# A two-layer decoder step on eight cores: the norms' factor by logarithm and exponential, and engine orders planned forwards and backwards

## The diff under test

`rms_root` takes Exp(-0.5 x Ln(sum + eps)), both on ScalarE, in place of Sqrt on ScalarE and a reciprocal on VectorE. The planner now makes the order in several ways (passes from the beginning and from the end in turns, then eight rounds with random shifts of the priorities), replays each at two DMA rates, and keeps the one with the least sum of ends. Some cost figures that only the planner reads change too. The sorted lists become heaps. The forward pass is in substance the old one; the backward pass mirrors it over users in place of dependences.

```diff
+TURNS = 3
+ROUNDS = 8
...
+        ops = self.order
+        n = len(ops)
+        at = {o: i for i, o in enumerate(ops)}
+        self.deps = [[at[d] for d in o.deps] for o in ops]
+        self.users = [[] for _ in ops]
+        for i, ds in enumerate(self.deps):
+            for d in ds:
+                self.users[d].append(i)
+        self.eng = [ENGS.index(o.eng) for o in ops]
+        way = [0.0] * n
+        for i in range(n - 1, -1, -1):
+            o = ops[i]
+            own = o.cost * DMA_BYTE + DMA_LAND if o.is_dma else o.cost + LAG[o.eng]
+            way[i] = own + max([way[u] for u in self.users[i]], default=0.0)
+        best = None
+
+        def look(prio):
+            nonlocal best
+            order, end = self.forward(prio)
+            t = sum(self.replay(order, byte) for byte in DMA_BYTES)
+            if best is None or t < best[0]:
+                best = (t, order, prio)
+            return end
+
+        end = look([i * STEP - way[i] for i in range(n)])
+        for _ in range(TURNS):
+            end = look([-x for x in self.backward([-x for x in end])])
+        rng = np.random.default_rng(1)
+        for k in range(ROUNDS):
+            prio = np.array(best[2]) + rng.normal(0.0, (100.0, 300.0)[k % 2], n)
+            end = look(prio.tolist())
+            look([-x for x in self.backward([-x for x in end])])
+        for i in best[1]:
+            self.ops[ops[i].eng].append(ops[i])
...
+    def backward(self, prio):
...
+                wire = max(wire, t + DMA_LAND) + o.cost * DMA_BYTE
+                out[i] = wire + 400.0 + DMA_ISSUE[o.eng]
+                free[e] = t + DMA_ISSUE[o.eng]
+            else:
+                out[i] = free[e] = t + o.cost
+            for d in deps[i]:
+                left[d] -= 1
+                lag = 0.0 if ops[d].is_dma or eng[d] == e else LAG[ops[d].eng]
+                at[d] = max(at[d], out[i] + lag)
+                if not left[d]:
+                    _push(soon[eng[d]], (at[d], prio[d], d))
+        return out
...
+    def replay(self, order, byte):
+
+        ops, deps, eng = self.order, self.deps, self.eng
+        free = [0.0] * len(ENGS)
+        wire = 0.0
+        table = None
+        end = [0.0] * len(ops)
+        for i in order:
+            o, e = ops[i], eng[i]
+            t = free[e]
+            for d in deps[i]:
+                lag = 0.0 if ops[d].is_dma or eng[d] == e else LAG[ops[d].eng]
+                t = max(t, end[d] + lag)
+            if o.is_dma:
+                free[e] = t + DMA_ISSUE[o.eng]
+                wire = max(wire, free[e] + 400.0) + o.cost * byte
+                end[i] = wire + DMA_LAND
+            else:
+                cost = o.cost
+                if o.kind is not None and o.kind != table:
+                    cost += TABLE_SWAP
+                    table = o.kind
+                end[i] = free[e] = t + cost
+        return max(end)
...
-                        cost=passes * max(_free(out), 64) / 2.4)
+                        cost=passes * max(_free(out), 64) / 2.4 + 1.3)
...
-            kind = 'root' if func == ACT.Sqrt else 'silu' if func == ACT.Silu else None
+            kind = 'root' if func in (ACT.Ln, ACT.Exp) else 'silu' if func == ACT.Silu else None
...
             r, rk = rstdR.next()
-            aact(r[:, 0:n], pb[:, 0:n], ACT.Sqrt, [pk, 'epsb'], [rk], bias=epsb[:, 0:1])
-            dve(lambda h: h.reciprocal(out=r[:, 0:n], in_=r[:, 0:n]), [rk], [rk], 150 + 6.2 * n)
+            aact(r[:, 0:n], pb[:, 0:n], ACT.Ln, [pk, 'epsb'], [rk], bias=epsb[:, 0:1])
+            aact(r[:, 0:n], r[:, 0:n], ACT.Exp, [rk], [rk], scale=-0.5)
             return r, rk
...
-            aact(on[0:n, :], po[0:n, :], ACT.Identity, [pok, sk], [onk], bias=s[0:n, 9:10], scale=s[0:n, 8:9])
+            act(lambda h: h.activation(out=on[0:n, :], in_=po[0:n, :], func=ACT.Identity, bias=s[0:n, 9:10], scale=s[0:n, 8:9]),
+                [pok, sk], [onk], 777)
```

More of the change, by code:

```diff
@@ L28 @@
 DMA_BYTE = 1.0 / 300.0
+DMA_BYTES = (1.0 / 340.0, 1.0 / 280.0)
+DMA_LAND = 3000.0
 TABLE_SWAP = 1290.0
 STEP = 130.0
+TURNS = 3
+ROUNDS = 8
 def _count(shape):
@@ L41, in _free, with _push, _pop, _next @@
     return _count(ap.shape[1:])
[L44 to L53, removed]
+def _push(heap, item):
+    i = len(heap)
+    heap.append(item)
+    while i:
+        j = (i - 1) // 2
+        if heap[j] <= item:
+            break
+        heap[i] = heap[j]
+        i = j
+    heap[i] = item
+def _pop(heap):
+    top = heap[0]
+    item = heap.pop()
+    n = len(heap)
+    if n:
+        i = 0
+        while 2 * i + 1 < n:
+            j = 2 * i + 1
+            if j + 1 < n and heap[j + 1] < heap[j]:
+                j += 1
+            if item <= heap[j]:
+                break
+            heap[i] = heap[j]
+            i = j
+        heap[i] = item
+    return top
+def _next(free, soon, ready):
+    best = None
+    for e in range(len(free)):
+        t = free[e]
+        if not ready[e]:
+            if not soon[e]:
+                continue
+            t = max(t, soon[e][0][0])
+        if best is None or t < best[0]:
+            best = (t, e)
+    return best
 class Op:
@@ new lines, in arrange, with forward @@
+        end = look([i * STEP - way[i] for i in range(n)])
[8 more added lines that the diff above has]
+            self.ops[ops[i].eng].append(ops[i])
+    def forward(self, prio):
+        ops, users, eng = self.order, self.users, self.eng
+        n = len(ops)
+        left = [len(d) for d in self.deps]
+        at = [0.0] * n
+        soon = [[] for _ in ENGS]
+        ready = [[] for _ in ENGS]
+        free = [0.0] * len(ENGS)
@@ L165, in arrange @@
         wire = 0.0
         table = None
[L167 to L187, removed]
+        end = [0.0] * n
@@ L188, in arrange @@
+        order = []
+        for i in range(n):
+            if not left[i]:
+                _push(soon[eng[i]], (0.0, prio[i], i))
+        while len(order) < n:
+            t, e = _next(free, soon, ready)
+            while soon[e] and soon[e][0][0] <= t:
+                x = _pop(soon[e])
+                _push(ready[e], x[1:])
+            i = _pop(ready[e])[1]
+            order.append(i)
+            o = ops[i]
             if o.is_dma:
-                free[e] = t + DMA_ISSUE[e]
+                free[e] = t + DMA_ISSUE[o.eng]
@@ L190, in arrange @@
                 wire = max(wire, free[e] + 400.0) + o.cost * DMA_BYTE
-                end = wire + 3000.0
+                stop = wire + DMA_LAND
             else:
                 cost = o.cost
[L194 to L200, removed]
+                if o.kind is not None and o.kind != table:
+                    cost += TABLE_SWAP
+                    table = o.kind
@@ L201, in arrange @@
+                stop = free[e] = t + cost
+            end[i] = stop
+            for u in users[i]:
                 left[u] -= 1
-                lag = 0.0 if o.is_dma or u.eng == e else LAG[e]
-                at[u] = max(at[u], end + lag)
+                lag = 0.0 if o.is_dma or eng[u] == e else LAG[o.eng]
+                at[u] = max(at[u], stop + lag)
                 if not left[u]:
-                    _put(soon[u.eng], (at[u], idx[u], u))
+                    _push(soon[eng[u]], (at[u], prio[u], u))
@@ new lines, in forward @@
+        return order, end
+    def backward(self, prio):
+        ops, deps, eng = self.order, self.deps, self.eng
+        n = len(ops)
+        left = [len(u) for u in self.users]
+        at = [0.0] * n
+        soon = [[] for _ in ENGS]
+        ready = [[] for _ in ENGS]
+        free = [0.0] * len(ENGS)
+        wire = 0.0
+        out = [0.0] * n
+        done = 0
+        for i in range(n):
+            if not left[i]:
+                _push(soon[eng[i]], (0.0, prio[i], i))
+        while done < n:
+            t, e = _next(free, soon, ready)
+            while soon[e] and soon[e][0][0] <= t:
+                x = _pop(soon[e])
+                _push(ready[e], x[1:])
+            i = _pop(ready[e])[1]
+            done += 1
+            o = ops[i]
+            if o.is_dma:
[11 more added lines that the diff above has]
+        return out
@@ L595, in mm @@
             return P.op('pe', lambda h: h.matmul(out, lhsT=lhsT, rhs=rhs, start=start, stop=stop), reads=reads, writes=writes,
-                        cost=passes * max(_free(out), 64) / 2.4)
+                        cost=passes * max(_free(out), 64) / 2.4 + 1.3)
         def tr(out, in_, ident, reads, writes):
-            return P.op('pe', lambda h: h.transpose(out, in_, ident), reads=reads, writes=writes, cost=max(_free(out), 64) / 2.4)
+            return P.op('pe', lambda h: h.transpose(out, in_, ident), reads=reads, writes=writes, cost=max(_free(out), 64) / 2.4 + 1.3)
         def tt(eng, out, a, b, op, reads, writes):
```

## What the kernel has to compute

```python
def rmsnorm(x, g):
    xf = x.astype(jnp.float32)
    y = xf * lax.rsqrt(jnp.mean(xf * xf, axis=-1, keepdims=True) + EPS)
    return (y * g.astype(jnp.float32)).astype(x.dtype)

def swiglu(x, w_gate, w_up, w_down):
    return (jax.nn.silu(x @ w_gate) * (x @ w_up)) @ w_down
...
        for i in range(DEPTH):
            j = i // N_MIXERS
            xn = rmsnorm(h, norm_mix[i])
            if i % N_MIXERS == 0:
                mix, buf = multiscale_pool_mix(xn, pool_prev[j], w_pool[j], pool_scale[j])
...
            else:
                mix, s = retention_mix(xn, pos, ret_prev[j], log_gamma, w_ret_in[j], ret_gn_w[j],
                                       ret_gn_b[j], w_ret_out[j], chunked)
...
            h = h + mix
            h = h + swiglu(rmsnorm(h, norm_ffn[i]), w_ffn_gate[i], w_ffn_up[i], w_ffn_down[i])
        return rmsnorm(h, norm_final), jnp.stack(new_pool), jnp.stack(new_ret)
```

## The kernel as it stood

| quantity | before |
|---|---|
| time, median of 3 | 1710.99 us |
| profiled execution: its time, its span on the slowest core | 1707.71 us, 1706.2 us |
| spans of the eight cores | 1684.0 to 1706.2 us |
| TensorE busy | 1628.2 us (95%) |
| VectorE, ScalarE, GpSimd busy | 920.4, 646.6, 539.0 us |
| chain that ended last, by engine | TensorE 81%, DMA 8%, VectorE 4%, ScalarE 2% |

### Profiler output for the unedited kernel

One profiled execution on the slowest core, in us unless ns is written; L12 is line 12 of the kernel. 1 busy time (PEld: TensorE's weight loads), 2 busy tenths in 40 slices (PEclk: granted clock), 3 DMA queues, 4 the chain that ended last, 5 costly groups with the idle time before them and its releaser, 6 DMA issues.

```text
span 1706.2 us, 32494 instructions; the slowest of 8 cores (1684.0 to 1706.2 us)
## 1 busy us (share of the span) xinstructions
PE 1628.2 (95%) x10945; PEld 1039.0 (61%) x10945; DVE 920.4 (54%) x1684; ACT 646.6 (38%) x1124; POOL 539.0 (32%) x830
## 2 busy tenths in 40 slices
PE   5899999999999999999999999899999999999996
PEld 4576666555565565666656656555565656666665
DVE  4842222755655683999384457258556557422226
ACT  3521012344433553544464535355543345310122
POOL 3000001457746631222230011024678475000011
PEclk9999999999999999999999999999999999999998
DMA  6616444233235457685879898967343241544412
GB/s 157 149 22 104 71 77 89 51 58 67 51 62 100 75 129 187 173 218 141 175 185 229 236 211 198 237 169 210 75 100 65 54 93 26 112 75 71 85 32 101
DMA packets 55745, 201.31 MB, mean 118 GB/s; under 512 B 6688, under 2 KB 21024, under 8 KB 45840
## 3 DMA queue, kind: packets, MB, share of 16 engines
q0 software_dynamic: 15840, 103.82, 35.2%
q1 hardware_dynamic: 39600, 95.07, 16.7%
q10 hardware_dynamic: 144, 0.35, 0.1%
HBM read 256.69 MB, written 47.25 MB: 178 GB/s over the span
## 4 chain that ended last, share of the span: by engine, by line
PE 81%; DMA 8%; DVE 4%; issue 3%; ACT 2%; POOL 2%; DVEq 0%; POOLq 0%; SPq 0%; ACTq 0%
PE pb L595 72%; PE po L595 4%; DMA U<-sret 4%; PE psU L595 2%; PE sx L595 2%; DMA nrs<-U 2%; DMA hB<-xT 1%; PE sx L599 1%; DMA hA<-xT 1%; DVE xn L607 1%; DVE U L607 1%; ACT on L615 1%; DVE hB L607 1%; POOL hC L604 0%; DVE hA L604 0%
## 5 line engine op out<-in xcount | busy, mean ns | idle before, releaser
L595 PE MATMUL pb<-xn,wring 128*128 128x352 bf16 (+3 forms) x5856 | 937.7, 308 | 9.4 <-ACT sg L615 5.0
L595 PEld LDWEIGHTS pb<-xn,wring 128*128 128x128 bf16 x5856 | 563.6, 98 | 304.0 <-issue 16.9
L595 PE MATMUL pb<-hC,wring 128*128 128x352 bf16 (+4 forms) x2576 | 425.8, 307 | 10.0 <-DVE hB L604 6.6
L595 PEld LDWEIGHTS pb<-hC,wring 128*128 128x128 bf16 x2576 | 248.6, 99 | 136.3 <-issue 16.0
L604 DVE TENSOR_TENSOR hC<-pb,sg 128x352 bf16<-128x352 f32 (+3 forms) x270 | 136.0, 506 | 349.5 <-PE pb L595 333.4
L615 ACT ACTIVATE sg<-pb 128x352 bf16<-128x352 f32 (+3 forms) x270 | 121.1, 450 | 469.9 <-PE pb L595 395.4
L595 PE MATMUL pb<-wring,xn 128*128 128x512 bf16 (+1 forms) x544 | 159.8, 380 | 2.6 <-DVE hB L604 1.7
L121 POOL DMA_DIRECT2D wring<-w_gu x44 | 24.5, 558 | 371.8 <-PE pb L595 340.8
L604 DVE TENSOR_TENSOR hB<-pb,hB 128x352 f32<-128x352 f32 (+4 forms) x152 | 72.9, 491 | 97.4 <-PE pb L595 96.8
L607 DVE SCALAR_TENSOR_TENSOR U<-psU,ksf,U 128x512 f32<-128x512 f32 x128 | 94.7, 743 | 29.0 <-DMA U<-sret 13.0
L604 DVE TENSOR_TENSOR hA<-pb,hA 128x352 f32<-128x352 f32 (+1 forms) x144 | 72.2, 510 | 67.7 <-PE pb L595 67.6
(11 more groups left out here) (147 smaller groups left out, 1752.3 us busy)
## 6 DMA issues: line engine op xcount, KB each, us to landing
wring<-w_gu POOLq DMA_DIRECT2D x44, 1024.0 KB, 10.8
U<-sret SPq DMA_DIRECT2D x64, 512.0 KB, 5.9
nrs<-U SPq DMA_DIRECT2D x64, 512.0 KB, 5.9
wring<-w_in POOLq DMA_DIRECT2D x24, 1024.0 KB, 10.4
wring<-w_d POOLq DMA_DIRECT2D x16, 768.0 KB, 9.1
wring<-w_d POOLq DMA_DIRECT2D x16, 640.0 KB, 10.5
wring<-w_out POOLq DMA_DIRECT2D x8, 1024.0 KB, 10.6
hA<-xT SPq DMA_DIRECT2D x2, 1408.0 KB, 15.4
```

What stands on the lines that cost most here:

```text
L595: return P.op('pe', lambda h: h.matmul(out, lhsT=lhsT, rhs=rhs, start=start, stop=stop), reads=reads, writes=writes, cost=passes * max(_fr ...
```

## On the chip

New time over old: 0.9775, so faster.

The kernel after the change takes 1670.66 us, the kernel before 1708.91 us (medians of 5 runs each); the ratio is 0.9775, with a 95% interval of 0.9758 to 0.9792. It is 38 us faster, 14 us beyond the near end of the range. In some executions of every kernel one die runs at a lower granted clock and the time is longer; the ratio and all times that follow leave these slow runs out (medians then 1670.5 and 1708.6 us).

The account below looks back on a forecast made before the run. TensorE was taken to bound the kernel, busy 1628.2 of 1706.2 us, leaving at most 78 us to win. Gains at the start, the end, between 900 and 1200 us and elsewhere summed to about 11 of 1711: 1699 us expected, range 1685 to 1711.

Parts of the forecast that it names:

- VectorE and ScalarE have slack in the FFNs, and most norms are hidden behind matmuls: Throughout the kernel: only the first and last norms lie open, so VectorE's 70 us less work shows little in the time.
- The sum is about 11 us.: Whole kernel: the gains at the start, the end, between 900 and 1200 us and elsewhere total about 11 us of 1711.
- the few open places: First norms, last norms and the stretch between 900 and 1200 us, where TensorE idles 27.1, 15.6 and 16.3 us nearby.
- The start: First 100 us: four short norms give about 3 us, and the better order some of a 6.1 us wait.
- the end: Last 106 us: one exposed reciprocal of 160 columns and a couple more delaying its neighbours give 1 to 2 us.
- the stretch around 900 to 1200 us: DMA share 0.82, state traffic sets part of the wait; VectorE's relief and the new order may give 3 to 5 us.
- the rest: Remaining stretches of the kernel: as much again as between 900 and 1200 us, where 3 to 5 us was claimed.
- The better order may take some of the 6.1 us.: At the start: TensorE waits 6.1 us to reuse the sum's bank; the new queue order may remove some of it.
- The 10.7 us behind the first squares are the load of the input and stay: At the start: TensorE's 10.7 us wait behind the first squares is the input's load and does not shrink.
- An exponential costs about what the root costs, and logarithm and exponential share one table: ScalarE at each norm: exponential 0.55 us at 352 columns, about 17 us added in all; the 30 table loads stay about as many.
- the strongest way to the other side: ScalarE: a table each adds 33 loads of 1.28 us, Silu comes late, a wrongly costed order opens waits: about 1722 us.

## Review

### Why the prediction missed: VectorE had no slack where the norms stand

**The main cause.** VectorE lost its 33 reciprocals, and the queues were planned for that; TensorE then waits less for VectorE around the norms. With the reciprocals put back on VectorE beside the norms, all queues else unchanged, TensorE's waits for VectorE rose from 11.7 to 34.7 us and the time to 1701.1 us, 31 of the 38 us lost again (an upper price, as that order was not planned for them). With each of them made to wait for the norm as well, so that the chain was long again, it was 1719.7 us. Neither part brings the gain alone: logarithm and exponential in the old queues took 1697.6 us, the new planner with root and reciprocal 1699.0.

The trace of the kernel before shows only part of this. TensorE stood 30.8 us for VectorE there: 11.5 us with a reciprocal in VectorE's unbroken work ahead, 10.2 us behind the norms' multiplications alone, 9.0 us behind loads of the retention state. After the change these are 0, 5.3 and 5.9 us. So the waits behind reciprocals as they stood are about 12 of the 38 us. That the rest comes from what the planner could place differently with VectorE free is argued from the runs, and not read from a trace.

**"VectorE and ScalarE have slack in the FFNs, and most norms are hidden behind matmuls".** This was the step that failed. VectorE was busy for only 54% of the span, but the planner fixes the order of its queue, and a reciprocal of 352 columns took 2.34 us of it at a norm, where VectorE also empties the banks that the matmuls write. With the reciprocals put back, an addition that empties a bank came behind 2.59 us of them and the norm's multiplications, and TensorE stood 0.88 and 0.95 us for banks there; all waits with such a reciprocal ahead came to 27.8 us. The profile of before held a warning: the longest waits were for ScalarE, but 28 waits for VectorE came to 30.8 us, nearly as much.

**"The sum is about 11 us."** The sum was made of the few open places and put too little on each; its own terms add up to 10 to 21 us, so that 11 also lies near their low end. The start was taken at 3 us and some of another 6.1, and gave 9.3 on the slowest core; the end at 1 to 2 us, and the last FFN with its tail gave 2.6 + 3.7 = 6.3; the stretch around 900 to 1200 us at 3 to 5, and the second half's first FFN gave 8.7, of which 4.0 were idle time; the rest at as much again, and four other stages gave 4.1 + 2.8 + 3.6 + 2.6 = 13.1.

**"The better order may take some of the 6.1 us."** The order was sized as a side effect. By itself, with square root and reciprocal kept, the new planner is worth 8 us; on top of the new factor, 17 us (1687.4 to 1670.5). The factor is worth 9 us in the old queues, 19 us together with the changed cost figures when the old kind of planning may use it, and 29 us under the new planner. Part of the 29 us is a wrong date: with root and reciprocal the planner takes the load of the input's third block to land at 27.5 us (its own figure), where the trace has 37. With that date alone put right, the new planner with root and reciprocal took 1688.7 us (three runs, 1688.3 to 1696.1), so that about 18 us are left to the factor. A shorter operation inside queues that stayed as they were in part lengthened other waits: with the factor alone in the old queues TensorE stood 37.9 us for ScalarE, 34.1 before, and 5.7 of them behind one root that ScalarE's queue held after squares of that block, which had not landed.

**"The 10.7 us behind the first squares are the load of the input and stay".** Right: the longest such wait is 12.2 us after the change. The load of the input's third block lands at 37 us in either kernel too. With only that date put right in the old planner, the first stage was 4.6 us shorter, but the whole, 1704.2 us, hardly less than the 1707.6 of the kernel before beside it.

**An exponential costs about what the root costs, and logarithm and exponential share one table.** Right: 495 ns beside 553 ns at 352 columns, and 38 loads for 33 logarithms and 33 exponentials, not some 33 more than the 30 of before. The Trainium skill, "ScalarE: Activation LUTs", section "Table sets: the hidden batching unit", names one set that holds both exp and ln; the trace agrees with its 38 loads. So the strongest way to the other side, a table load for each of the two functions, did not come about.

**What stays open.** The two parts together gain about 11 us more than the sum of each alone (7.8 + 19.4 against 38). Part of it is that the cores lie closer together after the change: in the profiled runs the slowest core is 5.7 us above the median core, and 10.4 before. Why the cores part was not tried. How much of the planner's 17 us is its method and how much a lucky order is not settled either: dating one load differently moved another stage by 6.5 us, and the kernel with the new planner and the old factor by 10 us, from three runs. The worth of the changed cost figures by themselves was not measured.

### What to carry to other kernels

Add up the bottleneck engine's waits by the engine waited for before you say that an engine has slack: here 28 waits for VectorE came to 30.8 us, and its busy share of 54% did not show them. Then look at what stood ahead of each: 9.0 of these us were loads and not VectorE's work. Work that does not lie on the longest chain can still cost the bottleneck engine, if it shares a queue with the instructions that empty the matmuls' banks: 74 us of reciprocals beside the norms cost 31 us. When an operation gets shorter or moves, plan the queues anew and measure both together: here the new factor in the old queues gave 9 us, the new planner with the old factor 8, and together they gave 38.

### What the hardware showed that was not expected

A table load cost its 1283 ns and little else: in the tail of the kernel before, the load begins 0.02 us after the instruction ahead of it ends, and the root follows at its end. In 17 switches of that trace 1.31 to 1.34 us lie between the activation ahead and the next.

```profile
1672.04 0.50 ACT L615 ACTIVATE sq<-hB 128x352 bf16<-128x352 f32 x1 [2.19 <-DVE hB L604]
...
1672.56 1.28 ACT L615 ACT_TABLE_LOAD   x1
...
1673.85 0.56 ACT L615 ACTIVATE rstd<-sx,epsb 128x352 f32<-128x352 f32 x1
```

VectorE's busy time fell by 52 us (920.4 to 868.1), not by the 69.7 us of the reciprocals: other groups got slower, the norm's multiplications of one half from a mean of 620 to 660 ns. No run explains it.
